# Softmax with a maximum over packed bands, weights cast on their way into the ring, and a new order of norm passes in a two-layer decoder trunk on eight cores

**Trace summary.** One profiled execution on the slowest core, in us unless ns is written; L12 is line 12 of the kernel. 1 busy time (PEld: TensorE's weight loads), 2 busy tenths in 40 slices (PEclk: granted clock), 3 DMA queues, 4 the chain that ended last, 5 costly groups with the idle time before them and its releaser, 6 DMA issues.

```text
span 4057.9 us, 54452 instructions; the slowest of 8 cores (4042.9 to 4057.9 us)
## 1 busy us (share of the span) xinstructions
PE 3472.0 (86%) x17792; PEld 1585.6 (39%) x17792; DVE 2357.3 (58%) x3235; ACT 1725.0 (43%) x2394; POOL 1500.3 (37%) x1022
## 2 busy tenths in 40 slices
PE   0327998899988998999988999889989999889996
PEld 0113443344433443444434444334434444334442
DVE  0214655566666665666665666566656665655665
ACT  0212554345445443345444454455434455434442
POOL 1201532354324443235324542245333353244533
PEclk9968998999999999999999999999999999989998
DMA  9896434543334434344345433344344433444332
GB/s 127 164 130 156 140 130 146 172 151 130 140 141 163 155 130 161 135 160 147 120 156 179 154 126 140 135 171 151 135 151 146 156 142 139 147 175 146 130 135 99
DMA packets 95847, 589.34 MB, mean 145 GB/s; under 512 B 11028, under 2 KB 11284, under 8 KB 41494
## 3 DMA queue, kind: packets, MB, share of 16 engines
q1 hardware_dynamic: 94038, 557.56, 39.1%
q0 software_dynamic: 1536, 28.31, 6.1%
HBM read 580.58 MB, written 61.87 MB: 158 GB/s over the span
## 4 chain that ended last, share of the span: by engine, by line
PE 76%; DMA 4%; DVE 4%; POOL 4%; ACT 4%; issue 4%; SPq 3%; another core or an unknown queue 1%; DVEq 0%; POOLq 0%; ACTq 0%
PE ps L245 74%; POOL xres L256 3%; DMA stg<-x 3%; SPq L276 3%; PE ps L438 2%; ACT vbg L253 1%; DVE st L403 1%; DMA ws<-wpk 1%; DVE st L404 1%; ACT xbf L253 1%; DMA vbg<-vnb 1%; ACT gaT L253 1%; ACT L253 1%; DVE mixed L266 0%
## 5 line engine op out<-in xcount | busy, mean ns | idle before, releaser
L245 PE MATMUL ps<-xT,ring 128*128 128x512 bf16 x8448 | 1975.4, 387 | 161.6 <-DVE mixed L266 74.3
L245 PEld LDWEIGHTS ps<-xT,ring 128*128 128x128 bf16 x8448 | 819.2, 99 | 1206.4 <-issue 303.9
L256 POOL TENSOR_TENSOR xres<-xres,gb 128x1024 f32<-128x1024 f32 x384 | 908.7, 2370 | 442.2 <-ACT xres L253 414.7
L256 POOL TENSOR_TENSOR tRb<-tRa,tRb 128x512 bf16<-128x512 bf16 x256 | 285.5, 1152 | 988.2 <-DVE tRa L266 988.2
L682 DVE RECIPROCAL rec<-ps 128x512 f32<-128x512 f32 x128 | 429.8, 3358 | 188.8 <-PE ps L245 188.8
L245 PE MATMUL ps<-ring,tRb 128*128 128x512 bf16 x2048 | 449.6, 380 | 4.2 <-POOL tRb L256 4.2
L256 POOL TENSOR_TENSOR sm_p<-sm_p,neghalf 128x2 f32<-128x2 f32 x64 | 44.4, 694 | 706.3 <-DVE sm_p L260 507.2
L245 PE MATMUL ps<-ring,xT 128*128 128x512 bf16 (+1 forms) x2048 | 304.3, 299 | 0.0
L253 ACT ACTIVATE xres<-xres,sm_p 128x1024 f32<-128x1024 f32 x128 | 156.6, 1237 | 323.4 <-DVE sm_p L266 317.5
L245 PEld LDWEIGHTS ps<-ring,tRb 128*128 128x128 bf16 x2048 | 199.6, 98 | 240.5 <-issue 7.9
L253 ACT ACTIVATE tRb<-ps,halfb 128x512 bf16<-128x512 f32 x256 | 175.9, 687 | 263.8 <-PE ps L245 263.8
(11 more groups left out here) (84 smaller groups left out, 3357.4 us busy)
## 6 DMA issues: line engine op xcount, KB each, us to landing
ring<-ws SPq DMA_DIRECT2D x416, 1024.0 KB, 5.3
xres<-x SPq DMA_DIRECT2D x64, 512.0 KB, 9.5
y<-xres SPq DMA_DIRECT2D x64, 512.0 KB, 2.9
stg<-x SPq DMA_DIRECT2D x60, 512.0 KB, 7.2
ws<-wpk POOLq DMA_DIRECT2D x26, 1024.0 KB, 77.4
ring<-ws SPq DMA_DIRECT2D x32, 512.0 KB, 3.8
gb<-gbr SPq DMA_DIRECT2D x6, 512.0 KB, 78.5
ws<-wpk POOLq DMA_DIRECT2D x2, 512.0 KB, 23.6
```

The lines of the kernel that those rows point to most:

```text
L245: P.add("pe", lambda e: e.matmul(out, lhsT, rhs, start=start, stop=stop), reads, writes)
L256: P.add(eng, lambda e: e.tensor_tensor(out=out, in0=in0, in1=in1, op=op), reads, writes)
```

**Timings so far.**

| what | value |
|---|---|
| time, median of 3 runs | 4058.87 us (4057.11 to 4059.47) |
| the profiled execution's own time, its span | 4059.7 us, 4057.9 us |
| busy share PE, DVE, ACT, POOL | 86%, 58%, 43%, 37% |
| cast transfers (queue q0) | 28.31 MB, 6.1% of 16 engines' span |
| spans of the eight cores | 4042.9 to 4057.9 us |

**Computes.**

```python
h = x @ W_in + b_in            # q|k|v|gate_A|u_B|v_B|gate_B|route_A|route_B
# branch A: banded 128-query blocks, two key blocks each
scores = q·k * 64**-0.5, masked to the band of 128 keys
m = maximum(max(scores), sink); p = exp(scores - m)
y_a = (p / (sum(p) + exp(sink - m))) @ v * silu(g_a)
# branch B: chunks of 128 positions
y_b = gelu(u_b) * (tril(W_s) @ layernorm(gelu(v_b)) + b_s) * silu(g_b)
merged = sigmoid(r_a) * (y_a @ P_a) + sigmoid(r_b) * (y_b @ P_b)
x = layernorm(ALPHA * x + merged @ W_out + b_out)
```

**Change tried.**

- Attention keeps the queries on the partitions. One matmul per block and head pair gives two heads by two key blocks; copy_predicated packs the valid halves of both key blocks into 128 columns; a reduction gives the maximum; exp sums its row; reciprocals are 128x8; GpSimd scales the probabilities, TensorE transposes them, and two multiplications by triangles spread them again. The matmuls against ones are gone.
- Ring loads of the first stages cast from the float32 weights straight into the ring slot; a slab is stored to DRAM in bf16 at its first, second or third use, and read from there afterwards.
- A bank is taken by its last use in program order; the spatial gating has banks of its own (pool G).
- The query projection of the next stage stands between the two merges, its key and value projections after them. Two multiplications or additions per stage go from GpSimd to VectorE; the passes of the LayerNorms are halved and moved to other places.
- The last stage's LayerNorm runs block by block with half-width stores.

```diff
@@ -230,16 +231,17 @@
...
     ps = [es.enter_context(nc.psum_tensor("ps%d" % i, [128, 512], F32)) for i in range(8)]
-    psT = ps[7][:].bitcast(BF16)
-    BD, BO = 5, 6
-    POOLS = {"A": [0, 1], "S": [2, 3, 4, 7], "W": [0, 1, 2, 3, 4]}
-    bank_ctr = {}
+    BX, BO, BT = 5, 6, 7
+    psX = ps[BX][:].bitcast(BF16)
+    psP = ps[BT][:].bitcast(BF16)
+    POOLS = {"A": [0, 1, 2], "S": [3, 4, 5], "G": [5, 6, 7], "W": [0, 1, 2, 3, 4]}
     def next_bank(pool):
-        lst = POOLS[pool]
-        c = bank_ctr.get(pool, 0)
-        bank_ctr[pool] = c + 1
-        return lst[c % len(lst)]
+        def last(b):
+            ops = list(P.readers.get(("ps", b), ())) + [P.last_w[k] for k in (("ps", b),) if k in P.last_w]
+            return max([o.idx for o in ops], default=-1)
+        return min(POOLS[pool], key=last)
...
     stages = []
     for i in range(NT // 2):
         stages += [(2 * i, 0), (2 * i + 1, 0), (2 * i, 1), (2 * i + 1, 1)]
     NS = len(stages)
-    slab_seq = []
+    slab_seq = [(0, S_Q), (0, S_KV)]
     for s, (t, l) in enumerate(stages):
-        slab_seq += [(l, S_Q), (l, S_KV)]
-        if s > 0:
-            pl = stages[s - 1][1]
-            slab_seq += [(pl, S_WO), (pl, S_WO + 1)]
-        slab_seq += [(l, k) for k in (S_VB, S_U, S_GB, S_GA, S_RA, S_RA + 1, S_RB, S_RB + 1, S_PB, S_PA)]
-    slab_seq += [(stages[-1][1], S_WO), (stages[-1][1], S_WO + 1)]
+        slab_seq += [(l, k) for k in (S_VB, S_U, S_GB, S_GA, S_RA, S_RA + 1, S_RB, S_RB + 1, S_PB)]
+        nxt = stages[s + 1][1] if s + 1 < NS else None
+        slab_seq += [(nxt, S_Q)] * (nxt is not None) + [(l, S_PA)] + [(nxt, S_KV)] * (nxt is not None)
...
+    STORE_AT = {(0, k): 0 if k >= S_RA else 1 for k in range(N_SLAB)}
...
@@ -378,9 +394,14 @@
             return
         wst["load"] = n + 1
         l, s = slab_seq[n]
-        slot = n % R_SLOTS
-        w = 2048 if s == S_KV else 4096
-        dma("sp", ring[:, slot, 0:w], ws[l][s][:, 0:w], (("cvt", l, s),), (("ring", slot),), ("ring", slot))
+        slot, w = n % R_SLOTS, 2048 if s == S_KV else 4096
+        o = ring[:, slot, 0:w]
+        if use_no[n] > STORE_AT[l, s]:
+            dma("sp", o, ws[l][s][:, 0:w], (("cvt", l, s),), RK(slot), ("ring", slot))
+            return
+        dma("pool", o, wpk[l, s][:, 0:w], (), RK(slot), ("ringc", slot))
+        if use_no[n] == STORE_AT[l, s]:
+            dma("sp", ws[l][s][:, 0:w], o, RK(slot), (("cvt", l, s),), ("cst", l, s))
...
-    def ln_gb(buf, j, gi, after=None):
-        d = xres[:, buf, j, :]
+    def ln_gb(buf, j, gi, eng="pool"):
         key = ("xres", buf, j)
-        tt("pool", d, d, gb[:, gi, :], ALU.mult, (key, ("gb", gi)), (key,))
-        tt("pool", d, d, gb[:, gi + 1, :], ALU.add, (key, ("gb", gi + 1)), (key,))
-        if after is not None:
-            after()
+        for h in range(2):
+            c = slice(h * 512, (h + 1) * 512)
+            d = xres[:, buf, j, c]
+            tt(eng, d, d, gb[:, gi, c], ALU.mult, (key, ("gb", gi)), (key,))
+            tt(eng, d, d, gb[:, gi + 1, c], ALU.add, (key, ("gb", gi + 1)), (key,))
...
-        def second(j):
+        def to_bf(j):
             if not last:
                 ln_apply("p", j, xbf[:, j, :], ("xbf", j), xres[:, buf, j, :], ("xres", buf, j))
+        def second(j):
             ln_apply("p", j, xres[:, buf, j, :], ("xres", buf, j), xres[:, buf, j, :], ("xres", buf, j))
-        def third(j):
-            def out_dma():
-                r0 = t * 512 + j * 128
-                dma("sp", y_d[r0:r0 + 128, :], xres[:, buf, j, :], (("xres", buf, j),), (("y", t, j),),
-                    ("yo", buf, j))
...
-                second(1)
+                for i in range(2):
+                    to_bf(i)
+                    second(i)
         release(2)
-        hooks.setdefault(("vb", 0), []).append(lambda: (ln_bias("p", 2), third(0)))
-        hooks.setdefault(("vb", 1), []).append(lambda: second(2))
-        hooks.setdefault(("vb", 2), []).append(lambda: (second(3), third(1)))
-        hooks.setdefault(("u", 0), []).append(lambda: third(2))
-        hooks.setdefault(("u", 2), []).append(lambda: third(3))
+        hook(hooks, ("vb", 2), lambda: ln_bias("p", 2))
+        for i, (k, f) in enumerate(((("vb", 3), to_bf), (("u", 0), second), (("u", 2), to_bf), (("gb", 0), second))):
+            hook(hooks, k, (lambda f, j: lambda: f(j))(f, 2 + i // 2))
...
+        for j in range(4):
+            hook(hooks, at[j], (lambda j: lambda: ln_gb(buf, j, gi))(j))
+            if l == 1:
+                hook(hooks, to[j], (lambda j: lambda: out_dma(j))(j))
...
+        def finish(j):
+            key = ("xres", buf, j)
+            stt(sm[k][:, 2, j:j + 1], mv[k][:, j, 0:1], -1.0, ALU.mult, sm[k][:, 1, j:j + 1], ALU.mult,
+                (("mv", k, j), ("f1", j)), (("f2", j),))
+            for h in range(2):
+                c = slice(h * 512, (h + 1) * 512)
+                d, hk = xres[:, buf, j, c], ("yh", j, h)
+                act(d, d, AF.Identity, (key, ("f1", j), ("f2", j)), (hk,), bias=sm[k][:, 2, j:j + 1],
+                    scale=sm[k][:, 1, j:j + 1])
+                eng = "pool" if j < 3 else "dve"
+                tt(eng, d, d, gb[:, gi, c], ALU.mult, (hk, ("gb", gi)), (hk,))
+                tt(eng, d, d, gb[:, gi + 1, c], ALU.add, (hk, ("gb", gi + 1)), (hk,))
+                r0 = t * 512 + j * 128
+                dma("sp", y_d[r0:r0 + 128, c], d, (hk,), (("y", t, j, h),), ("yf", j, h))
...
+    def lnin_before(s, hooks):
+        load, stats, apply = lnin_parts(s)
+        hook(hooks, ("r", 10), lambda: (load(0), load(1)))
+        hook(hooks, ("q", 1), lambda: stats(0))
+        hook(hooks, ("pa", 1), lambda: apply(0))
+        hook(hooks, ("pa", 3), lambda: apply(1))
+        hook(hooks, ("pa", 6), lambda: (load(2), load(3)))
...
             ln_apply(k, j, d, key, d, key)
-            ln_gb(buf, j, 0)
         for j in range(4):
-            hooks.setdefault(("gb", j), []).append((lambda j: lambda: load(j))(j))
-            hooks.setdefault(("r", 2 + 4 * j), []).append((lambda j: lambda: fin(j))(j))
+            if s > 0:
+                hook(hooks, ("r", 4 + j), (lambda j: lambda: load(j))(j))
+            hook(hooks, (("r", 15), ("pb", 1), ("pb", 3), ("pb", 5))[j], (lambda j: lambda: app(j))(j))
+            hook(hooks, (("r", 15), ("pb", 1), ("q", 0), ("q", 1))[j],
+                 (lambda j: lambda: ln_gb(buf, j, 0, "pool" if j < 2 else "dve"))(j))
...
@@ -629,7 +723,7 @@
         for c in range(4):
             b = fm_tile(slot, c, "W")
             act(gbT[:, c, :], ps[b][:], AF.Silu, (("ps", b), ("cs",)), (("gbT", c),), bias=bfm(l, B_GB + c))
-            tt("pool", uT[:, c, :], uT[:, c, :], gbT[:, c, :], ALU.mult, (("uT", c), ("gbT", c)), (("uT", c),))
+            tt("dve", uT[:, c, :], uT[:, c, :], gbT[:, c, :], ALU.mult, (("uT", c), ("gbT", c)), (("uT", c),))
             run_hooks(hooks, ("gb", c))
...
-        def scores(j, hk):
-            for kb in ((1,) if (first and j == 0) else (0, 1)):
-                b = next_bank("S")
-                mm(ps[b][:], kpad[l][:, hk, (j + kb) * 128:(j + kb + 1) * 128],
-                   qT[:, j, :, :].rearrange("p c q -> p (c q)"), True, True,
-                   (("kpad", l),) + tuple(("qT", c) for c in range(4)), (("ps", b),))
-                pi = (j % 2) * 4 + hk * 2 + kb
-                act(PT[:, pi, :], ps[b][:], AF.Exp, (("ps", b),), (("PT", pi),), scale=0.125)
-                if kb == 0:
-                    stt(PT[:, pi, :], PT[:, pi, :], bigrow[:, 0:1], ALU.max, mprev[l][:, hk, :], ALU.min,
-                        (("PT", pi), ("bigrow",), ("mprev", l)), (("PT", pi),))
-                else:
-                    tt("dve", PT[:, pi, :], PT[:, pi, :], mcur[:], ALU.min, (("PT", pi), ("mcur",)), (("PT", pi),))
+        def scores(j, c):
+            q = j % 2
+            b = next_bank("S")
+            mm(ps[b][:], qT[:, j, c, :], kpad[l][:, :, j * 128:(j + 2) * 128], True, True,
+               (("kpad", l), ("qT", c)), (("ps", b),))
+            o = ps[b][:].rearrange("p (h b k) -> p h b k", h=2, b=2)
+            if first and j == 0:
+                sel, sk = negc[:].unsqueeze(1).to_broadcast([128, 2, 128]), (("negc",),)
+            else:
+                sel, sk = o[:, :, 0, :], ()
+            P.add("dve", lambda e: e.copy_predicated(
+                out=o[:, :, 1, :], mask=upper[:].bitcast(mybir.dt.uint16).rearrange("p (h k) -> p h k", h=2), data=sel),
+                (("ps", b), ("upper",)) + sk, (("ps", b),))
+            P.add("dve", lambda e: e.tensor_reduce(
+                out=nmx[:, q, 2 * c:2 * c + 2], in_=o[:, :, 1, :], axis=mybir.AxisListType.X, op=ALU.max, negate=True),
+                (("ps", b),), (("nmx", q, c),))
+            si = l * 8 + 2 * c
+            stt(nmx[:, q, 2 * c:2 * c + 2], nmx[:, q, 2 * c:2 * c + 2], 0.125, ALU.mult, nsink[:, si:si + 2], ALU.min,
+                (("nmx", q, c), ("nsink",)), (("nmx", q, c),))
+            for hk in range(2):
```

(182 more changed lines are left out.)

265 lines of the change are left out of this document (146 added, 119 removed).

**Predicted.** The prediction took transfers to bound the first 350 us and TensorE the steady part. It summed 4059 - 165 (start) + 25 (second layer's casts) - 120 (steady part) - 15 (end) = 3784 us, range 3690 to 3900.

**Outcome.** Faster: a run takes 10.1% less time than it did.

The changed kernel takes 3659.3 us against 4059.2: ratio 0.8994 [0.8950, 0.9038], 400 us less. (In some executions of either kernel one die shows a lower clock and takes some per cent longer; the ratios leave these out.)

What follows compares the result with a forecast made beforehand.

Steps and rivals of the forecast that it cites:

- The start: First 350 us, bound by transfers: casts straight into the ring gain about 165 us; the second layer's casts may cost 25.
- The steady part: 31 stages bound by TensorE: most of 8.2 us a stage of spatial gating waits goes; 4 us net, 120 us.
- The sum: VectorE's work per stage: four reciprocals of 3.36 us out; score steps 18 us, triangles 10, GpSimd's work 5 to 8 in.
- The reason given for the gain: Spatial gating: own banks and the multiplication off GpSimd should remove most of TensorE's 236.5 us of waits.
- The forecast way to a slower kernel: Route projections: VectorE's in-order chain frees score banks late, each stage costs 7 us more, about 4125 us; slower 0.05.
- The end: From 4000 us, TensorE busy 27.2 of 58 us: finishing block by block saves about 15 us.

**Why the prediction was right in direction and too small.**

**The main cause.** Of the 400 us, the casts straight into the ring give about 160: with them alone the kernel took 3901.0 us, ratio 0.9604, all of it before the fifth stage. Most of the rest, 220.3 us, lies in the 27 stages from the fifth on, where TensorE no longer waits behind a queue of other engines around the spatial gating (236.5 us of waits before, none of these after). 211 of the 220.3 us lie in two stages of four, those that stored y and loaded the x rows of the next tile before. Banks by last use, own banks for the gating and the product of u and gate on VectorE give 81.2 us of the 220.3. Most of the rest goes with the new places of norm passes and loads: in the one kind of stage where it can be read by itself, undoing them brings back 11.4 of 13.3 us. The table has the length of the 27 stages and the means of the four kinds of stage, in us, on the slowest core, from the bias addition of one stage's value projection to that of the next. Tiles go in pairs; the odd tile is the second.

| kernel | 27 stages | odd tile, layer 1 | even tile, layer 0 | odd tile, layer 0 | even tile, layer 1 |
|---|---|---|---|---|---|
| before | 3180.7 | 124.6 | 126.4 | 111.9 | 109.3 |
| before, with the new banks and the product on VectorE | 3099.5 | 120.6 | 122.1 | 109.2 | 108.1 |
| the change, with the attention of before | 2928.8 | 106.6 | 110.0 | 110.0 | 107.0 |
| the change | 2960.4 | 107.3 | 111.1 | 111.4 | 108.4 |
| the change, last norm passes and stores of y put back | 2979.4 | 112.5 | 113.7 | 108.4 | 107.0 |
| the change, loads and copies of x rows put back | 2967.4 | 108.1 | 112.2 | 111.2 | 107.8 |
| the change, all moved passes and loads put back | 3451.4 | 118.7 | 145.5 | 135.5 | 110.3 |

**The start, forecast as 165 us gained and 25 given back: about right.** That bias addition of the fifth stage came 173.9 us earlier in the change and 160.3 us earlier with the casts alone, against 140 us net. Stage 0 was to end near 185 us; the bias of stage 1's value projection is added at 170.0.

**The steady part, forecast as 4 us a stage: the step that failed.** The forecast took the waits around the spatial gating, 8.2 us a stage, as the gain, which was right in that they went, and gave half of it back because VectorE was to get about 20 us more work a stage (13.4 us of reciprocals out; 18 us of score steps, 10 us of triangles and 5 to 8 us from GpSimd in) and so to be nearly as full as TensorE in the route projections. It did not. VectorE's busy time rose by 0.8 us a stage (1982.4 us in the 27 stages before, 2003.6 after), and in the route projections its share fell, on average of 23 stages from 79% to 64%, with TensorE at 99.5% and 97.5%. The windows of the 27 stages before, in the change, and in the change with the attention of before (start:end, length, busy us of PE, PEld, DVE, ACT, POOL, clock, DMA share, GB/s):

```profile
736.80:3917.50 3180.70, 2921.12 (x15006) 1333.48 (x15005) 1982.37 (x2688) 1457.17 (x2023) 1258.18 (x836) 0.97 0.41 147
562.90:3523.30 2960.40, 2870.88 (x15445) 1345.01 (x15446) 2003.57 (x4282) 1539.34 (x3429) 1049.62 (x948) 1.00 0.46 160
541.90:3470.70 2928.80, 2854.06 (x15005) 1312.63 (x15006) 2069.61 (x3117) 1453.57 (x2021) 835.58 (x732) 1.00 0.47 162
```

The route projections of one stage (even tile, layer 1), before and after:

```profile
1498.80:1532.50 33.70, 33.70 (x170) 14.42 (x169) 25.91 (x28) 17.76 (x31) 0.00 (x0) 1.00 0.30 109
1279.50:1310.50 31.00, 30.33 (x161) 13.53 (x160) 19.92 (x59) 21.04 (x80) 6.13 (x6) 1.00 0.40 138
```

The sum counted the reciprocals that leave with the old attention and nothing else. Sixteen clamps a stage (9.1 us) and the products with the reciprocals (2.8 us) leave with them, and the product with gate_A falls from 1407 to 690 ns. VectorE's groups before, 500 to 3900 us:

```profile
L266 DVE SCALAR_TENSOR_TENSOR PT<-PT,bigrow,mprev 128x512 bf16<-128x512 bf16 x226 | 168.2, 744 | 27.0 <-ACT PT L253 26.7
L256 DVE TENSOR_TENSOR gaT<-t,gaT 128x512 bf16<-128x512 f32 x116 | 163.2, 1407 | 12.8 <-DVE t L256 0.9
L256 DVE TENSOR_TENSOR PT<-PT,mcur 128x512 bf16<-128x512 bf16 x232 | 96.4, 416 | 6.1 <-ACT PT L253 6.1
L256 DVE TENSOR_TENSOR t<-ps,rec 128x512 f32<-128x512 f32 x116 | 80.2, 692 | 19.1 <-PE ps L245 16.6 <-DVE rec L682 0.7
```

The new steps themselves were sized about right (1.1 us forecast for a score step, 421 + 425 + 182 ns measured), the triangles too large (two passes of 685 ns a block, 5.5 us a stage, not 10). The stages became 8.2 us shorter (117.8 to 109.6 us). That this equals the 8.2 us of waits is chance: the time in which TensorE was not busy fell from 259.6 to 89.5 us, 6.3 us a stage, new waits for the merge steps and the scaled probabilities included, and its busy time fell by 50.2 us, 1.9 us a stage. Of the 125 us that the forecast was short, 116 lie in these 27 stages (220.3 us against 104.5), 18 ahead of them, and the end took 12 back.

**The clock, which the forecast left out.** Around a wait of 9 us TensorE's granted clock stood at 0.50 to 0.55, the lower of its two levels (1.2 GHz) for nearly all of 10 us. Windows of 5 us of the kernel before:

```profile
2075.00:2080.00 5.00, 0.00 (x0) 0.00 (x0) 0.00 (x0) 4.97 (x7) 4.86 (x4) 0.50 0.30 121
2080.00:2085.00 5.00, 4.71 (x19) 2.21 (x20) 1.33 (x3) 1.28 (x3) 1.98 (x2) 0.55 1.06 320
```

Without these waits the granted clock of the 27 stages is 1.00 instead of 0.97. With the attention of before in the changed kernel TensorE ran the same matmuls as before (15,005 and 15,006 recorded) in 2854.1 us of busy time instead of 2921.1. So about 67 us of its steady gain can be put down to the clock.

**The reason given for the gain was half right.** The forecast put the end of the waits down to own banks and the product off GpSimd. Alone these gave 94 us (ratio 0.9767), 81.2 of them in the 27 stages, and the long stages stayed long (120.6 and 122.1 us). From there to the changed kernel with the attention of before, another 170.7 us, the long stages lose 14.0 and 12.1 us and the other two kinds at most 1.1. So nothing that works in every stage alike gave this gain. With the last norm passes and stores of y put back, the kernel took 3650.5 us, no more than the change, but only because its first stages were 28.8 us shorter: its 27 stages took 19.0 us more, and a stage of an odd tile in layer 1 took 112.5 us instead of 107.3. With the loads of x rows put back that stage took 108.1 us. With all moved passes and loads put back it took 118.7 us, and TensorE waited there around the spatial gating again. So in this stage either move alone keeps part of the gain, and all undone together bring back 11.4 of the 13.3 us by which the change is below the kernel with the banks and the product. In the stages with residual rows another wait, told below, hides this part. The order of the regions and the merge additions that went to VectorE were never undone by themselves, so their share stays open.

**The largest edit cost time.** With the attention of before put into the changed kernel it took 3610.8 us, 48 us less by the medians. In the profiled executions the new softmax costs 31.6 us in the 27 stages, 1.2 us a stage, and the fifth stage starts 21.0 us later.

**The forecast way to a slower kernel was real, through another engine.** The forecast feared VectorE's chain in the route projections. With the residual passes put back between these projections (and the other moves undone) the kernel took 4188.9 us, since GpSimd scales the probabilities in program order behind 5.48 us of passes for each block, and TensorE waited 256.0 us for them. So the new softmax needs the moved passes. It does not pay for them.

**The end, forecast as 15 us: too large.** From the last value projection to the end it was 140.4 us before and 137.0 after. In the last 60 us of the change VectorE was busy 38.8 us and TensorE 36.6. That the last stage's merges have no next query projection between them, and that merge steps and passes stand behind the last matmuls, is read from the code and not tested.

**What to carry to other kernels.**

Mark one operation per stage and look at the length of each stage, not at the total alone: two of four stages held nearly all of the loss here, and a part that was put back and left the total as it was had cost 19 us in the steady stages and gained more at the start. When new work goes to an engine, list all that leaves with the old: here sixteen clamps and four products a stage left with the four reciprocals, and the engine was no fuller than before. A wait that is named after one engine's result can end only when several in-order queues are cleared, so undo the parts one by one and together; here the two moves undone together cost a stage 11.4 us, alone 5.2 and 0.8, and the largest edit of the change, the softmax, cost 48 us. Before work is put into an engine's idle stretch, see what short operations of the critical chain will stand behind it there.

**What the runs showed of the hardware.**

VectorE operations with two operands in SBUF took 1.5 to 3 times as long beside GpSimd's passes: the product of u and gate 425 ns in the change and 1304 with the passes put back, the clamps 416 and 770, 744 and 1117, without and with the last passes between the route projections; vnh, with one large SBUF operand, 543 and 1247. The merge steps and the sums into xres, which read PSUM, stayed at 680 to 688 ns. The Trainium skill, "SBUF — State Buffer", section "Who interferes with whom", says that a VectorE instruction with two SBUF inputs contends with a GpSimd instruction that reads SBUF, and one in a 2-port mode too; the rows of the product and the clamps agree, and for vnh no run here shows the mode. In the changed kernel vnh at 1247 ns instead of 543 brought no wait of TensorE for vnh by name, but the 27 stages with the passes put back took 2979.4 us instead of 2960.4.

An operation on 256 numbers is not short there: sm_i took 2.29 us in the timeline above beside a pass, and 153 ns on average in the changed kernel with only the x loads put back.
